# The strict causal mask of the second attention, moved from products on TensorE to selects on GpSimd

## The chip, the cores and the metric

The kernel runs on one core of a Trainium2 chip. The time is device time in microseconds (us) from start to end of one execution. TensorE (PE in the profile) multiplies, VectorE (DVE) and ScalarE (ACT) work elementwise, GpSimd (POOL) does small elementwise work and issues some DMAs, SyncE (SP) issues the loads of the weights. Each engine runs its own instructions in order and waits on semaphores for the others.

## The reference

A block of gated linear attention and an MLP come first, then a second block with stick-breaking attention (8 heads of 128) beside a gated linear recurrence. Sequence 256, width 2048, all in float32. The change concerns the attention of the second block:

```python
z = einsum(q_blk, k) * scale
mask = k_pos[None, :] < q_pos[:, None]
log_fail = where(mask, log_sigmoid(-z), 0.0)
after = cumsum(log_fail, reverse=True) - log_fail
log_w = log_sigmoid(z) + after
w = where(mask, exp(log_w), 0.0)
out = einsum(w, v)
```

With softplus(z) = -log_sigmoid(-z), the logarithm of a weight is z minus the softplus of this key and of all keys between it and the query.

## The kernel before

The weights of all projections lie in memory as 64 panels (`PANELS`, `t` from 0) of 2048 x 512. Each panel has 8 chunks (`c` from 0) of two 128-row tiles. SyncE loads chunk after chunk into a ring of four (`raw`), ScalarE rounds a chunk to `w_hi` (L775), VectorE subtracts for `w_lo` (L1092), and TensorE makes 12 products of 512 columns per chunk (L446, L447, L449). Behind its chunk each engine's code inserts the work of the rest of the block. That order is written out by hand: `after(t, c)` for TensorE, `before(t, c)` for ScalarE and VectorE, whose `before(t, c)` comes ahead of the split of the chunk that reuses the slot of chunk `c`. ScalarE's split waits until TensorE has used that chunk; VectorE's waits for ScalarE's.

The second attention takes panels 55 to 58 (the second panel of values, two of the attention's gate, the first of the recurrence's gate), two heads in each:

- after chunk 0, TensorE (`sb_logits`) writes the transposed logits of both heads into `aux`, keys on partitions, queries on 384 columns (L656 and L658). The two halves of the queries stand in swapped order, so columns 0 to 127 hold late queries with early keys, which no mask touches, and columns 128 to 383 the two blocks on the diagonal. One product of 256 columns per head (L661) adds there `neg_mask` (-2^100 where a key is not before its query) through the identity `ident_r` and signals `z_ready`.
- `before(t, 1)` and `before(t, 2)`, one head each: ScalarE makes ln(1 + exp(-|z|)) in three operations (L1034 to L1036), VectorE adds max(z, 0) (L1527, from PSUM), rounds the sum to `sp_hi` (L1530), and subtracts for `sp_lo` (L1531), which signals `sp_out`.
- after chunk 3, TensorE (`sb_breaks`) waits for `sp_out` of each head and subtracts the sums of the softplus with `below` (L671) and `neg_ones` (L675); `lw_ready`.
- `before(t, 4)`: ScalarE takes the exponential of both heads to `wts` (L1040); `w_out_s`.
- after chunk 5, TensorE (`sb_values`) multiplies by the values (L687, L688); VectorE copies the result out in `before(t, 6)`.

In panels 57 and 58 the previous panel was a gate: `before(t, 0)` of ScalarE then scales it and takes its tanh (L850, L852), with a load of the function table, and another load for the logarithm follows (L1029). In panel 57, `before(t, 3)` also multiplies a turned gate panel by the finished heads on VectorE (L1321, L1327) with roundings on ScalarE (L925). GpSimd builds constants at the start, issues eight DMAs and makes powers (L393), the last of them in panel 54; afterwards it has nothing to do.

Of the kernel before, what the change touches and what calls it, by code (L numbers as in the profile page):

```python
# [5 lines left out]
F32R = mybir.dt.float32r  # L6
ALU = mybir.AluOpType
ACT = mybir.ActivationFunctionType
AX = mybir.AxisListType

P = 128
# [83 lines left out]
def gated_block_kernel(nc, weights, x, x_turned, columns, w_gate_low, w_gate_up, gla_b_gate, gla_o_norm,  # L95
                       final_norm, q_norm_gain_2, k_norm_gain_2, lru_w_a_2, lru_w_x_2, out):
    ctx = ExitStack()
    with ctx:
        def sb(name, shape, dt=F32):
            return ctx.enter_context(nc.sbuf_tensor(name, shape, dt))  # L100

        def sem(name):
            return ctx.enter_context(nc.semaphore(name))
# [10 lines left out]
        stage = sb("stage", [P, 2, TT, N])  # L114
        ident = sb("ident", [P, P])
        suffix = sb("suffix", [P, P], F32R)
        ident_r = sb("ident_r", [P, P], F32R)
        below = sb("below", [P, P], F32R)
        neg_ones = sb("neg_ones", [P, P], F32R)
        neg_mask = sb("neg_mask", [P, P], F32R)  # L120
        neg_half = sb("neg_half", [P, 8])
        par = sb("par", [P, P])
        qk_gain = sb("qk_gain", [P, 4])
# [130 lines left out]
        kq_sq, kq_red = sem("kq_sq"), sem("kq_red")  # L254
        v2_act, v2_dve = sem("v2_act"), sem("v2_dve")
        z_ready, ln_out, sp_out = sem("z_ready"), sem("ln_out"), sem("sp_out")
        lw_ready, w_out_s, y_ready, y_out = sem("lw_ready"), sem("w_out_s"), sem("y_ready"), sem("y_out")
        prod_out = sem("prod_out")
        out_ready, half_done = sem("out_ready"), sem("half_done")
# [83 lines left out]
        @block.gpsimd  # L343
        def _(pool):
            steps = [0]

            def link(ins):
                steps[0] += 1
                ins.then_inc(pool_chain, 1)
                pool.wait_ge(pool_chain, steps[0])  # L350

            def triangle(m, value, op, base=0):

                link(pool.memset(m, value))
                link(pool.affine_select(out=m, in_=m, compare_op=op, fill=0.0, base=base,
                                        pattern=[[-1, P]], channel_multiplier=1))

            link(pool.memset(ident[:, :], 0.0))
            link(pool.affine_select(out=ident[:, :], in_=ident[:, :], compare_op=ALU.not_equal,
                                    fill=1.0, base=0, pattern=[[-1, P]], channel_multiplier=1))  # L360
            pool.memset(neg_half[:, :], -0.5).then_inc(consts, 1)
            link(pool.memset(gate_w[:, :, :].bitcast(F32), 0.0))
            link(pool.memset(g_low[:, :].bitcast(F32), 0.0))
            pool.memset(spans[:, :, :].bitcast(F32), 0.0).then_inc(consts, 1)
            triangle(draft[:, 2, :], 1.0 / 16, ALU.is_gt)
            link(pool.affine_select(out=draft[:, 2, 0:CHUNK], in_=draft[:, 2, 0:CHUNK],
                                    compare_op=ALU.is_ge, fill=0.0, base=CHUNK - 1,
                                    pattern=[[0, CHUNK]], channel_multiplier=-1))

            for t, p0, a, b in ((0, 64, 0, 1), (1, 64, 2, 3), (1, 0, 5, 7), (1, 64, 6, 7)):
                link(pool.memset(spans[p0:p0 + 64, t, a:b].bitcast(F32), 1.0 / 16))
            triangle(draft[:, 0, :], -1.0, ALU.is_ge)
            triangle(draft[:, 1, :], -2.0 ** 100, ALU.is_ge)
            pool.tensor_copy(suffix[:, :], draft[:, 2, :])
            pool.tensor_copy(ident_r[:, :], ident[:, :])
            pool.tensor_copy(below[:, :], draft[:, 0, :])
            pool.tensor_copy(neg_mask[:, :], draft[:, 1, :])
            pool.memset(neg_ones[:, :].bitcast(F32), -1.0).then_inc(consts, 1)  # L380
            pool.wait_ge(chunk_used, 3)
            pool.dma_start(w_up_gate, w_gate_up).then_inc(up_in, 16)
            pool.wait_ge(chunk_used, CH - 2)
            pool.dma_start(b_gate, gla_b_gate[0].partition_broadcast(P)).then_inc(bias_in, 16)
            pool.wait_ge(chunk_used, CH)
            pool.dma_start(qk_gain[:, 0:1], q_norm_gain_2[0].rearrange("(p a) -> p a", a=1)).then_inc(gain_in, 16)
            pool.dma_start(qk_gain[:, 1:2], k_norm_gain_2[0].rearrange("(p a) -> p a", a=1)).then_inc(gain_in, 16)
            pool.dma_start(o_gain[:, :], gla_o_norm[0].partition_broadcast(P)).then_inc(gain_in, 16)

            def power(i):  # L390
                pool.wait_ge(ms_ready, i + 1)
                w = ST_WIDTH[i]
                pool.tensor_tensor(rs[:, i, 0:w], ms[:, i, 0:w], neg_half[:, 0:w], ALU.pow)\  # L393
                    .then_inc(rs_ready, 1)

            pool.wait_ge(consts, 3)
            for i in range(ST_MLP):
                power(i)
            pool.wait_ge(chunk_used, CH * (FIRST_O + 1))
            pool.wait_ge(tp_lo, groups_before(FIRST_O + 1))  # L400
            pool.dma_start(fin_gain, final_norm.partition_broadcast(P)).then_inc(late_in, 16)
            pool.dma_start(lru_w[:, 0, :, :], lru_w_a_2[0].rearrange("g i j -> i g j")).then_inc(late_in, 16)
            pool.dma_start(lru_w[:, 1, :, :], lru_w_x_2[0].rearrange("g i j -> i g j")).then_inc(late_in, 16)
            for i in range(ST_MLP, ST_ALL):
                power(i)


        @block.tensor
        def _(pe):
# [236 lines left out]
            def sb_logits(h0):  # L646

                pair = (h0, h0 + 1)
                if h0 == 0:
                    pe.wait_ge(tp_hi, groups_before(55))  # L650
                    pe.wait_ge(tp_lo, groups_before(55))
                else:
                    pe.wait_ge(y_out, h0)
                for hd in pair:
                    b = aux[:, hd % 2, :]
                    pe.matmul(b[:, 0:S], k2_t[:, hd, 0:P], q2_t[:, hd, :], start=True, stop=False,  # L656
                              skip_group_check=True)
                    pe.matmul(b[:, S:S + P], k2_t[:, hd, P:S], q2_t[:, hd, 0:P], start=False, stop=False,  # L658
                              skip_group_check=True)
                for hd in pair:  # L660
                    pe.matmul(aux[:, hd % 2, P:S + P], ident_r[:, :],  # L661
                              neg_mask[:, :].unsqueeze(1).to_broadcast([P, 2, P]), start=False, stop=False,
                              skip_group_check=True).then_inc(z_ready, 1)

            def sb_breaks(h0):
# [12 lines left out]

            def sb_values(h0):
                for hd in (h0, h0 + 1):  # L680
                    pe.wait_ge(w_out_s, hd + 1)
                    pe.wait_ge(v2_act, hd // 4 + 1)
                    pe.wait_ge(v2_dve, hd // 4 + 1)
                    b = aux[:, hd % 2, :]
                    w = wts[:, hd % 2, :]
                    v = slice(hd * P, (hd + 1) * P)
                    pe.matmul(b[:, 0:S], v2[:, 0, v], w[:, 0:S], start=True, stop=False, skip_group_check=True)  # L687
                    pe.matmul(b[:, 0:P], v2[:, 1, v], w[:, S:S + P], start=False, stop=True,  # L688
                              skip_group_check=True).then_inc(y_ready, 1)
# [71 lines left out]
        def _(act):  # L761
# [51 lines left out]
            def before(t, c):  # L813
# [213 lines left out]
                if 55 <= t <= 58:  # L1027
                    if c == 1:
                        act.preload_act_table_set("natural_log_exp_and_others")  # L1029
                    if c in (1, 2):  # L1030
                        hd = 2 * (t - 55) + c - 1
                        act.wait_ge(z_ready, hd + 1)
                        e = soft[:, hd % 2, :]
                        link(act.activation(e, aux[:, hd % 2, 0:384], ACT.Abs))  # L1034
                        link(act.activation(e, e, ACT.Exp, scale=-1.0))
                        act.activation(e, e, ACT.Ln, bias=1.0).then_inc(ln_out, 1)  # L1036
                    if c == 4:
                        for hd in (2 * (t - 55), 2 * (t - 55) + 1):
                            act.wait_ge(lw_ready, hd + 1)
                            act.activation(wts[:, hd % 2, :], aux[:, hd % 2, 0:384], ACT.Exp)\  # L1040
                                .then_inc(w_out_s, 1)

            def run(t):
# [35 lines left out]
        def _(dve):  # L1079
# [86 lines left out]
            def before(t, c):  # L1166
# [354 lines left out]
                if 55 <= t <= 58:  # L1521
                    if c in (1, 2):
# [1 line left out]
                        dve.wait_ge(ln_out, hd + 1)  # L1524
                        i = hd % 2

                        link(dve.scalar_tensor_tensor(out=soft_sp[:, i, :], in0=aux[:, i, 0:384],  # L1527
                                                      scalar=0.0, in1=soft[:, i, :], op0=ALU.max,
                                                      op1=ALU.add))
                        link(dve.tensor_copy(sp_hi[:, i, :], soft_sp[:, i, :]))  # L1530
                        dve.tensor_tensor(sp_lo[:, i, :], soft_sp[:, i, :], sp_hi[:, i, :].bitcast(F32),  # L1531
                                          ALU.subtract).then_inc(sp_out, 1)
# [104 lines left out]
```

## Time and profile before

| | us |
|---|---|
| median of 3 runs (1415.68 to 1416.5) | 1416.39 |
| the profiled execution | 1415.32 |
| its span in the trace | 1413.5 |
| PE busy | 1407.3 |
| DVE busy | 867.0 |
| ACT busy | 730.9 |
| POOL busy | 26.4 |

The granted clock of TensorE was 1.0 of its full speed. A row of a timeline gives the start from the beginning of the span, the duration, the engine, the line of the kernel, the operation with output and inputs, and how often it stands in the row; in brackets the engine's idle time before it and what ended that. PEld is the load of weights for a product. Columns such as 128x384 are partitions by elements. The tiles `soft`, `soft_sp`, `wts` and others lie in one large tile, which the trace names `arena`; `aux` is part of `banks`. The ends of products are modelled, so their starts are the safer measure.

### The profile page before, as it was taken

To read this page: it belongs to the slowest core of one execution; us is meant where nothing else is said; L and a number is where in the kernel's file an instruction comes from. 1 tells how busy PE (TensorE), PEld (TensorE's weight loads), DVE (VectorE), ACT (ScalarE), POOL (GpSimd) and SP (SyncE) were. 2 spreads that over 40 slices of the span, in tenths; PEclk is the share of its full clock that TensorE was granted. 3 is DMA by queue.
4 is the path that set the end of the run, shared out by engine and by line. 5 is a ranking of instruction groups with operands and counts; after the bars stand their busy time and mean duration, and the time that the engine had idled before them with its cause. 6 is when DMAs were issued, how large, how long until landed. Compare 5 with 4: busy or idle time off the path is not lost. (4 is left out here: it accounts for less than half of the span.)

```text
span 1413.5 us, 17739 instructions
## 1 busy us (share of the span) xinstructions
PE 1407.3 (100%) x7208; PEld 1247.9 (88%) x7208; DVE 867.0 (61%) x917; ACT 730.9 (52%) x874; POOL 26.4 (2%) x46
## 2 busy tenths in 40 slices
PE   9999999999999999999999999999999999999999
PEld 7888888888899889998899888998888888888888
DVE  6766565665666555665556655565666786565654
ACT  7655555555554444454344443445564675666642
POOL 2000000000000000000000000000000001000000
PEclk9999999999999999999999999999999999999999
DMA  9544555566566666666666666665655556545573
GB/s 364 193 170 164 184 177 205 189 225 226 194 194 208 198 205 205 198 201 203 206 200 202 201 203 207 197 203 183 210 192 184 171 180 212 175 149 179 185 235 131
DMA packets 78272, 279.49 MB, mean 198 GB/s; under 512 B 8752, under 2 KB 9776, under 8 KB 77808
## 3 DMA queue, kind: packets, MB, share of 16 engines
q1 hardware_dynamic: 76176, 273.12, 58.4%
q0 software_dynamic: 864, 3.41, 0.7%
q10 hardware_dynamic: 1152, 1.84, 0.4%
q8 instruction: 57, 0.93, 0.3%
q14 instruction: 23, 0.19, 0.0%
HBM read 276.24 MB, written 2.10 MB: 197 GB/s over the span
## 5 line engine op out<-in xcount | busy, mean ns | idle before, releaser
L1092 DVE TENSOR_TENSOR w_lo<-raw,w_hi 128x1024 fp32r<-128x1024 f32 x508 | 619.7, 1224 | 496.6 <-ACT w_hi L775 492.2
L775 ACT ACTIVATE w_hi<-raw 128x1024 fp32r<-128x1024 f32 x508 | 534.7, 1056 | 621.7 <-PE banks L449 432.4
L446 PE MATMUL banks<-w_hi,xb 128*128 128x512 f32 x764 | 290.2, 380 | 0.0
L447 PE MATMUL banks<-w_lo,xb 128*128 128x512 f32 x764 | 289.6, 379 | 0.0
L449 PE MATMUL banks<-w_hi,xb 128*128 128x512 f32 x764 | 289.6, 379 | 0.0
L446 PE MATMUL banks<-w_hi,xa 128*128 128x512 f32 x752 | 288.3, 383 | 0.3 <-DVE w_lo L1092 0.2
L449 PE MATMUL banks<-w_hi,xa 128*128 128x512 f32 x752 | 285.0, 379 | 0.0
L447 PE MATMUL banks<-w_lo,xa 128*128 128x512 f32 x752 | 285.0, 379 | 0.0
L482 PE MATMUL banks<-xa,w_hi 128*128 128x512 f32 x1024 | 242.3, 379 | 0.0
L482 PEld LDWEIGHTS banks<-xa,w_hi 128*128 128x128 f32 x1024 | 184.3, 190 | 20.8
L449 PEld LDWEIGHTS banks<-w_hi,xb 128*128 128x128 f32 x764 | 144.4, 189 | 20.5
L447 PEld LDWEIGHTS banks<-w_lo,xb 128*128 128x128 f32 x764 | 144.4, 189 | 20.2
L446 PEld LDWEIGHTS banks<-w_hi,xb 128*128 128x128 f32 x764 | 144.4, 189 | 20.2
L446 PEld LDWEIGHTS banks<-w_hi,xa 128*128 128x128 f32 x752 | 142.2, 189 | 20.4 <-DVE w_lo L1092 1.1
L449 PEld LDWEIGHTS banks<-w_hi,xa 128*128 128x128 f32 x752 | 142.1, 189 | 20.2
L447 PEld LDWEIGHTS banks<-w_lo,xa 128*128 128x128 f32 x752 | 142.2, 189 | 19.1
L482 PEld LDWEIGHTS banks<-xa,w_lo 128*128 128x128 f32 x1024 | 134.2, 191 | 6.9
L482 PE MATMUL banks<-xa,w_lo 128*128 128x256 f32 x1024 | 134.9, 275 | 0.0
L393 POOL TENSOR_TENSOR rs<-ms,neg_half 128x2 f32<-128x2 f32 (+1 forms) x12 | 13.9, 1162 | 1114.0 <-DVE ms L1132 1114.0
L806 ACT ACTIVATE arena<-h 128x512 f32<-128x512 f32 (+1 forms) x26 | 18.9, 726 | 10.9 <-DVE h L1221 10.4
L1221 DVE SCALAR_TENSOR_TENSOR h<-banks,scl,h 128x512 f32<-128x512 f32 x32 | 22.5, 744 | 0.0
L1292 DVE TENSOR_TENSOR xb<-stage,xb 128x512 fp32r<-128x512 f32 x32 | 20.6, 685 | 0.0
(216 smaller groups left out, 646.5 us busy)
## 6 DMA issues: line engine op xcount, KB each, us to landing
raw<-in_weights SPq DMA_DIRECT2D x510, 512.0 KB, 4.0
h<-in_x SPq DMA_DIRECT2D x2, 1024.0 KB, 9.2
arena<-in_x_turned SPq DMA_DIRECT2D x6, 256.0 KB, 7.1
result<-stage ACTq DMA_DIRECT2D x6, 256.0 KB, 4.5
raw<-in_weights SPq DMA_DIRECT2D x4, 256.0 KB, 4.3
arena<-in_final_norm POOLq DMA_DIRECT2D x1, 1024.0 KB, 7.0
arena<-in_w_gate_up POOLq DMA_DIRECT2D x1, 512.0 KB, 7.1
arena<-in_gla_b_gate POOLq DMA_DIRECT2D x1, 512.0 KB, 8.4
```

What stands on the lines that cost most here:

```text
L393: pool.tensor_tensor(rs[:, i, 0:w], ms[:, i, 0:w], neg_half[:, 0:w], ALU.pow)\
L446: pe.matmul(o, xh[:, kt, xs], woven(w_hi, slot, k), start=kt == 0, stop=False)
L447: pe.matmul(o, xh[:, kt, xs], woven(w_lo, slot, k), start=False, stop=False)
L449: return pe.matmul(o, xl[:, kt, xs], woven(w_hi, slot, k), start=False, stop=kt == KT - 1 or ends)
L482: last = pe.matmul(banks[:, own + j, 0:width], w[:, slot, k, j * P:(j + 1) * P], xa[:, kt, 0:width // S, :].rearrange("p h (a b) -> p h b ...
L775: act.activation(w_hi[:, n % RING, :, :], raw[:, n % RING, :, :], ACT.Copy)\
L806: act.activation(junk_to, src, ACT.Square, accum_out=sums[:, col:col + 1])\
L1092: dve.tensor_tensor(w_lo[:, n % RING, :, :], raw[:, n % RING, :, :], w_hi[:, n % RING, :, :].bitcast(F32), ALU.subtract).then_inc(lo_ready, 1)
L1221: last = dve.scalar_tensor_tensor(out=hj[:, tt, :], in0=acc(q, tt), scalar=scl[:, RM2 + tt:RM2 + tt + 1], in1=hj[:, tt, :], op0=ALU.mult, ...
L1292: dve.tensor_tensor(xb_lo[:, k:k + 2, :], stage_u(b, g), xb_hi[:, k:k + 2, :].bitcast(F32), ALU.subtract).then_inc(tp_lo, 1)
```

## The change

The mask products and their two constants go. The last logits' product of each head signals `z_ready`. GpSimd instead puts zeros by `affine_select` into columns 128 to 383 of the softplus (`soft_sp`) between VectorE's sum and its rounding, and of the weights (`wts`) between ScalarE's exponential and TensorE's values. Three semaphores are new: `sp_sum`, `sp_kept`, `w_kept`. ScalarE takes the weights as exp(-|x|) in two operations instead of exp(x) in one.

```diff
--- before.py
+++ after.py
@@ -114,10 +114,8 @@
         stage = sb("stage", [P, 2, TT, N])
         ident = sb("ident", [P, P])
         suffix = sb("suffix", [P, P], F32R)
-        ident_r = sb("ident_r", [P, P], F32R)
         below = sb("below", [P, P], F32R)
         neg_ones = sb("neg_ones", [P, P], F32R)
-        neg_mask = sb("neg_mask", [P, P], F32R)
         neg_half = sb("neg_half", [P, 8])
         par = sb("par", [P, P])
         qk_gain = sb("qk_gain", [P, 4])
@@ -254,6 +252,7 @@
         kq_sq, kq_red = sem("kq_sq"), sem("kq_red")
         v2_act, v2_dve = sem("v2_act"), sem("v2_dve")
         z_ready, ln_out, sp_out = sem("z_ready"), sem("ln_out"), sem("sp_out")
+        sp_sum, sp_kept, w_kept = sem("sp_sum"), sem("sp_kept"), sem("w_kept")
         lw_ready, w_out_s, y_ready, y_out = sem("lw_ready"), sem("w_out_s"), sem("y_ready"), sem("y_out")
         prod_out = sem("prod_out")
         out_ready, half_done = sem("out_ready"), sem("half_done")
@@ -372,11 +371,8 @@
             for t, p0, a, b in ((0, 64, 0, 1), (1, 64, 2, 3), (1, 0, 5, 7), (1, 64, 6, 7)):
                 link(pool.memset(spans[p0:p0 + 64, t, a:b].bitcast(F32), 1.0 / 16))
             triangle(draft[:, 0, :], -1.0, ALU.is_ge)
-            triangle(draft[:, 1, :], -2.0 ** 100, ALU.is_ge)
             pool.tensor_copy(suffix[:, :], draft[:, 2, :])
-            pool.tensor_copy(ident_r[:, :], ident[:, :])
             pool.tensor_copy(below[:, :], draft[:, 0, :])
-            pool.tensor_copy(neg_mask[:, :], draft[:, 1, :])
             pool.memset(neg_ones[:, :].bitcast(F32), -1.0).then_inc(consts, 1)
             pool.wait_ge(chunk_used, 3)
             pool.dma_start(w_up_gate, w_gate_up).then_inc(up_in, 16)
@@ -403,6 +399,20 @@
             pool.dma_start(lru_w[:, 1, :, :], lru_w_x_2[0].rearrange("g i j -> i g j")).then_inc(late_in, 16)
             for i in range(ST_MLP, ST_ALL):
                 power(i)
+
+            def keep_earlier(m):
+
+                m = m[:, P:384].rearrange("p (n t) -> p n t", t=P)
+                return pool.affine_select(out=m, in_=m, compare_op=ALU.is_gt, fill=0.0, base=0,
+                                          pattern=[[0, 2], [1, P]], channel_multiplier=-1)
+
+            for h0 in range(0, SH, 2):
+                for hd in (h0, h0 + 1):
+                    pool.wait_ge(sp_sum, hd + 1)
+                    keep_earlier(soft_sp[:, hd % 2, :]).then_inc(sp_kept, 1)
+                for hd in (h0, h0 + 1):
+                    pool.wait_ge(w_out_s, hd + 1)
+                    keep_earlier(wts[:, hd % 2, :]).then_inc(w_kept, 1)
 
 
         @block.tensor
@@ -656,10 +666,6 @@
                     pe.matmul(b[:, 0:S], k2_t[:, hd, 0:P], q2_t[:, hd, :], start=True, stop=False,
                               skip_group_check=True)
                     pe.matmul(b[:, S:S + P], k2_t[:, hd, P:S], q2_t[:, hd, 0:P], start=False, stop=False,
-                              skip_group_check=True)
-                for hd in pair:
-                    pe.matmul(aux[:, hd % 2, P:S + P], ident_r[:, :],
-                              neg_mask[:, :].unsqueeze(1).to_broadcast([P, 2, P]), start=False, stop=False,
                               skip_group_check=True).then_inc(z_ready, 1)
 
             def sb_breaks(h0):
@@ -678,7 +684,7 @@
 
             def sb_values(h0):
                 for hd in (h0, h0 + 1):
-                    pe.wait_ge(w_out_s, hd + 1)
+                    pe.wait_ge(w_kept, hd + 1)
                     pe.wait_ge(v2_act, hd // 4 + 1)
                     pe.wait_ge(v2_dve, hd // 4 + 1)
                     b = aux[:, hd % 2, :]
@@ -1037,7 +1043,9 @@
                     if c == 4:
                         for hd in (2 * (t - 55), 2 * (t - 55) + 1):
                             act.wait_ge(lw_ready, hd + 1)
-                            act.activation(wts[:, hd % 2, :], aux[:, hd % 2, 0:384], ACT.Exp)\
+                            w = wts[:, hd % 2, :]
+                            link(act.activation(w, aux[:, hd % 2, 0:384], ACT.Abs))
+                            act.activation(w, w, ACT.Exp, scale=-1.0)\
                                 .then_inc(w_out_s, 1)
 
             def run(t):
@@ -1524,9 +1532,10 @@
                         dve.wait_ge(ln_out, hd + 1)
                         i = hd % 2
 
-                        link(dve.scalar_tensor_tensor(out=soft_sp[:, i, :], in0=aux[:, i, 0:384],
-                                                      scalar=0.0, in1=soft[:, i, :], op0=ALU.max,
-                                                      op1=ALU.add))
+                        dve.scalar_tensor_tensor(out=soft_sp[:, i, :], in0=aux[:, i, 0:384], scalar=0.0,
+                                                 in1=soft[:, i, :], op0=ALU.max, op1=ALU.add)\
+                            .then_inc(sp_sum, 1)
+                        dve.wait_ge(sp_kept, hd + 1)
                         link(dve.tensor_copy(sp_hi[:, i, :], soft_sp[:, i, :]))
                         dve.tensor_tensor(sp_lo[:, i, :], soft_sp[:, i, :], sp_hi[:, i, :].bitcast(F32),
                                           ALU.subtract).then_inc(sp_out, 1)
```

TensorE after chunk 0 of panel 55, before (L656 and L658 are the logits' products, L446 begins chunk 1):

```order
4101 L656 MATMUL banks<-arena 128x256
4102 L658 MATMUL banks<-arena 128x128
4103 L656 MATMUL banks<-arena 128x256
4104 L658 MATMUL banks<-arena 128x128
4105 L661 MATMUL banks<-neg_mask,ident_r 128x256 x2
4106 L446 MATMUL banks<-w_hi,xa 128x512
4107 L447 MATMUL banks<-w_lo,xa 128x512
```

and in the changed kernel, where the same lines are L666, L668 and L456:

```order
4101 L666 MATMUL banks<-arena 128x256
4102 L668 MATMUL banks<-arena 128x128
4103 L666 MATMUL banks<-arena 128x256
4104 L668 MATMUL banks<-arena 128x128
4105 L456 MATMUL banks<-w_hi,xa 128x512
4106 L457 MATMUL banks<-w_lo,xa 128x512
```

The two mask products are gone, nothing stands in their place.

VectorE from chunk 0 to chunk 2 of panel 57, before, with the semaphores that each instruction waits for (`dve_chain` is VectorE's own):

```order
500 L1527 SCALAR_TENSOR_TENSOR arena<-banks,arena 128x384 [waits ln_out]
501 L1530 CAST sp_hi<-arena 128x384 [waits dve_chain]
502 L1531 TENSOR_TENSOR sp_lo<-arena,sp_hi 128x384 [waits dve_chain]
503 L1092 TENSOR_TENSOR w_lo<-raw,w_hi 128x1024 [waits hi_ready]
504 L1527 SCALAR_TENSOR_TENSOR arena<-banks,arena 128x384 [waits ln_out]
505 L1530 CAST sp_hi<-arena 128x384 [waits dve_chain]
506 L1531 TENSOR_TENSOR sp_lo<-arena,sp_hi 128x384 [waits dve_chain]
```

and changed:

```order
500 L1535 SCALAR_TENSOR_TENSOR arena<-banks,arena 128x384 [waits ln_out]
501 L1539 CAST sp_hi<-arena 128x384 [waits sp_kept]
502 L1540 TENSOR_TENSOR sp_lo<-arena,sp_hi 128x384 [waits dve_chain]
503 L1100 TENSOR_TENSOR w_lo<-raw,w_hi 128x1024 [waits hi_ready]
504 L1535 SCALAR_TENSOR_TENSOR arena<-banks,arena 128x384 [waits ln_out]
505 L1539 CAST sp_hi<-arena 128x384 [waits sp_kept]
506 L1540 TENSOR_TENSOR sp_lo<-arena,sp_hi 128x384 [waits dve_chain]
```

The order is the same; the rounding of each head (L1530, now L1539) waits for GpSimd instead of VectorE's own sum.

ScalarE in panel 57, from the second head's logarithm to the splits behind the exponentials, before (L1040 is the exponential):

```order
348 L1036 ACTIVATE arena<-arena 128x384
349 L775 ACTIVATE w_hi<-raw 128x1024
350 L925 ACTIVATE xb<-arena 128x2x256 x2
351 L775 ACTIVATE w_hi<-raw 128x1024
352 L1040 ACTIVATE arena<-banks 128x384 x2
353 L775 ACTIVATE w_hi<-raw 128x1024 x4
```

and changed (L1047 takes the magnitude, L1048 the exponential):

```order
354 L1042 ACTIVATE arena<-arena 128x384
355 L781 ACTIVATE w_hi<-raw 128x1024
356 L931 ACTIVATE xb<-arena 128x2x256 x2
357 L781 ACTIVATE w_hi<-raw 128x1024
358 L1047 ACTIVATE arena<-banks 128x384
359 L1048 ACTIVATE arena<-arena 128x384
360 L1047 ACTIVATE arena<-banks 128x384
361 L1048 ACTIVATE arena<-arena 128x384
362 L781 ACTIVATE w_hi<-raw 128x1024 x4
```

Two operations have become four, ahead of four splits of weights.

## Rows read from the trace of the kernel before

**Rows 1.** The page's part 1: busy us, share, instructions of each engine.
```profile
PE 1407.3 (100%) x7208; PEld 1247.9 (88%) x7208; DVE 867.0 (61%) x917; ACT 730.9 (52%) x874; POOL 26.4 (2%) x46
```

**Rows 2.** Timeline of the weight loads, panels 57 and 58; in brackets idle before, and releaser.
```profile
1266.29 0.19 PEld L671 LDWEIGHTS banks<-sp_hi,below 128*128 128x128 f32 x1 [0.43 <-DVE sp_lo L1531]
...
1292.27 0.19 PEld L671 LDWEIGHTS banks<-sp_hi,below 128*128 128x128 f32 x1 [0.43 <-DVE sp_lo L1531]
```

**Rows 3.** Timeline of PE, panel 55 (start us, us, what).
```profile
1207.14 0.39 PE L658 MATMUL banks<-arena 128*128 128x128 f32 x2
1207.28 0.48 PE L661 MATMUL banks<-neg_mask,ident_r 128*128 128x256 f32 x2
...
1207.81 0.38 PE L447 MATMUL banks<-w_lo,xa 128*128 128x512 f32 x1
...
1222.77 0.39 PE L688 MATMUL banks<-arena 128*128 128x128 f32 x2
...
1223.21 0.38 PE L447 MATMUL banks<-w_lo,xa 128*128 128x512 f32 x1
```

**Rows 4.** Timeline of DVE, panel 55.
```profile
1210.31 0.56 DVE L1527 SCALAR_TENSOR_TENSOR arena<-banks,arena 128x384 f32<-128x384 f32 x1 [1.68 <-ACT arena L1036]
1210.90 0.36 DVE L1530 CAST sp_hi<-arena 128x384 fp32r<-128x384 f32 x1
...
1211.77 1.22 DVE L1092 TENSOR_TENSOR w_lo<-raw,w_hi 128x1024 fp32r<-128x1024 f32 x1
1213.02 0.56 DVE L1527 SCALAR_TENSOR_TENSOR arena<-banks,arena 128x384 f32<-128x384 f32 x1
...
1214.01 0.56 DVE L1531 TENSOR_TENSOR sp_lo<-arena,sp_hi 128x384 fp32r<-128x384 f32 x1
```

**Rows 5.** Timeline of DVE, panel 57.
```profile
1263.56 1.22 DVE L1092 TENSOR_TENSOR w_lo<-raw,w_hi 128x1024 fp32r<-128x1024 f32 x1
1264.70 0.55 DVE L1527 SCALAR_TENSOR_TENSOR arena<-banks,arena 128x384 f32<-128x384 f32 x1
```

**Rows 6.** Timeline of POOL, start of the program.
```profile
3.32 0.29 POOL L355 TENSOR_SCALAR_AFFINE_SELECT arena<-arena 128x128 f32<-128x128 f32 x1
3.68 0.24 POOL L366 TENSOR_SCALAR_AFFINE_SELECT arena<-arena 128x64 f32<-128x64 f32 x1
...
4.86 0.79 POOL L355 TENSOR_SCALAR_AFFINE_SELECT arena<-arena 128x128 f32<-128x128 f32 x1
```

**Rows 7.** Timeline of DVE, start of the program.
```profile
4.80 0.69 DVE L1546 TENSOR_TENSOR w_lo<-raw,w_hi 128x512 fp32r<-128x512 f32 x1 [4.80 <-ACT w_hi L1054]
```

**Rows 8.** The page's part 5, DVE's split of half as many columns.
```profile
L1292 DVE TENSOR_TENSOR xb<-stage,xb 128x512 fp32r<-128x512 f32 x32 | 20.6, 685 | 0.0
```

**Rows 9.** Timeline of all engines, a power on POOL in the second block.
```profile
1126.45 0.17 DVE L1132 TENSOR_SCALAR ms<-sums 128x8 f32<-128x8 f32 x1
...
1126.70 2.54 POOL L393 TENSOR_TENSOR rs<-ms,neg_half 128x8 f32<-128x8 f32 x1 [61.56 <-DVE ms L1132]
...
1129.28 1.23 DVE L1518 TENSOR_TENSOR stage<-stage,rs 128x1024 f32<-128x1024 f32 x1 [1.53 <-POOL rs L393]
```

**Rows 10.** Timeline of ACT, panel 55.
```profile
1211.41 0.47 ACT L1034 ACTIVATE arena<-banks 128x384 f32<-128x384 f32 x1
1211.91 0.52 ACT L1035 ACTIVATE arena<-arena 128x384 f32<-128x384 f32 x1
1212.47 0.52 ACT L1036 ACTIVATE arena<-arena 128x384 f32<-128x384 f32 x1
```

**Rows 11.** Timeline of the weight loads, panel 55.
```profile
1215.55 0.19 PEld L671 LDWEIGHTS banks<-sp_hi,below 128*128 128x128 f32 x1
```

**Rows 12.** Timeline of ACT, panel 57.
```profile
1269.14 1.04 ACT L775 ACTIVATE w_hi<-raw 128x1024 fp32r<-128x1024 f32 x1
1270.09 0.85 ACT L1040 ACTIVATE arena<-banks 128x384 f32<-128x384 f32 x2
```

**Rows 13.** Timeline of the weight loads, values' products in panel 57.
```profile
1272.92 0.30 PEld L687 LDWEIGHTS banks<-arena 128*128 128x128 f32 x2
```

## The prediction

> **What bounds the kernel now.** I read the page's busy shares first: TensorE is busy for 1407.3 of 1413.5 us [rows 1], so only what shortens TensorE's own work, or makes it wait, can move the end. Next I read the table of waits over the second attention, which runs in panels 55 to 58, and the weight loads behind it. TensorE stands still there only at the second head's products with `below`, in panels 57 and 58, 0.43 us each time, and VectorE's low half of the softplus (`sp_lo`) releases it [rows 2]. In panels 55 and 56 the same chain arrives in time. So the question is not what a mask product costs but how late the softplus chain becomes. I call the four times two heads pair 1 (panel 55) to pair 4 (panel 58).
>
> **What is removed from TensorE.** Eight products of `neg_mask`, two in each pair. Their own durations overlap, so I go by starts. With them, from the last L658 (1207.14) to L447 (1207.81) it is 0.67 us. After the values' products, which have the same shapes and nothing like the mask behind them, it is 0.44 us (1222.77 to 1223.21) [rows 3]. A pair saves 0.23 us, four pairs 0.92 us. That is what is won if nothing comes later.
>
> **What is added to the softplus chain.** On VectorE the sum (L1527) used to be followed by the rounding (L1530) after 0.59 us, 1210.31 to 1210.90 [rows 4]. Now a select on GpSimd of 128x256 stands between them, twice in each pair. VectorE works in order: behind its wait for `sp_kept` stand the rounding, the rest, the next split of weights and the second head's sum. So the second head's `sp_lo` is later by the first select and by the second, wherever VectorE has no idle time between the heads. In panel 57 it has none: the split (1263.56) is followed by the second sum after 1.14 us (1264.70) [rows 5].
>
> The select itself: 128x128 took 0.29 us and 128x64 took 0.24 us with VectorE at rest [rows 6]. That is 0.05 us for 64 columns, so 256 columns come to 0.29 + 0.10 = 0.39 us; I round up to 0.40, since only two widths carry the slope. Bounds: 0.29 us, the price of half the columns, below (it can't be negative, VectorE stands and waits for it), and 0.79 us above, the one select of 128x128 that ran beside VectorE's split [rows 6, 7]. GpSimd is the one that gives way there, since that split took 0.69 us, as the 32 others of its shape did on average [rows 8]. I am near the lower bound because during the softplus selects VectorE has nothing to run.
>
> In the Trainium skill, GPSIMD Engine Reference, section "Key points", the two engines share their SBUF interfaces and collide when VectorE has two SBUF inputs. The 0.79 us against 0.29 us agree. By that rule the softplus selects stay quick, and only those of the weights can meet a split.
>
> The hops: from VectorE's end to GpSimd's start 1126.62 to 1126.70, 0.08 us; back 1129.24 to 1129.28, 0.04 us [rows 9]. They replace the 0.03 us from the sum's end (1210.87) to the rounding. So one select lengthens the chain by X = 0.40 + 0.08 + 0.04 - 0.03 = 0.49 us.
>
> **Pairs 1 and 2.** ScalarE's logarithm for head two ended at 1212.99 [rows 10] and held back its sum at 1213.02, while VectorE could have begun 1.14 us after 1211.77, at 1212.91 [rows 4, 5]. With the select of head one it is VectorE that is late: the sum starts at 1212.91 + X. (ScalarE comes no later, its split waits for a TensorE that is 0.23 us earlier.) The rest starts 0.99 us and one X after the sum (0.99 from 1213.02 to 1214.01), lasts 0.56 us, and TensorE needs 0.05 us to react (third pair: 1264.70 + 0.98 + 0.56 = 1266.24, weights loaded from 1266.29 [rows 2]). That is 1214.51 + 2X = 1215.49. TensorE used to load there at 1215.55 [rows 11] and now comes at 1215.32. It waits 0.17 us, and the pair keeps 0.23 - 0.17 = 0.06 us. Pair 2 repeats these rows. Together: -0.12 us.
>
> **Pairs 3 and 4.** TensorE already waits, so the chain alone sets when it goes on: the tanh of the gate panel and two table loads stand ahead of it on ScalarE, and none of it waits for the mask products. The 0.23 us saved only turn into a longer wait, and the whole 2X = 0.98 us is lost, in each of them. Together: +1.96 us.
>
> **The second set of selects.** The exponential of the weights becomes two operations on ScalarE, then a select. Two exponentials took 0.85 us from 1270.09 in panel 57, the tightest of the four [rows 12]. Afterwards they start 0.98 us later, 1271.07, and four operations at a pitch of 0.50 us (magnitude to exponential, 1211.41 to 1211.91 [rows 10]) end at 1273.09; hop, select and hop give 1273.61. TensorE wants the second head's weights from 1272.92 [rows 13], later by the same 0.98: 1273.90. Hidden under chunks 4 and 5, with 0.29 us left. With the 0.56 us pitch of the later steps the margin is 0.11 us. In the other pairs nothing holds ScalarE before the exponentials, and two chunks of some 2.7 us (1407.3 us over 512 chunks [rows 1]) cover the 2.5 us of four operations, hops and select. Cost: nothing. If that cover goes, it is at most 0.4 us, since 0.79 for the select and the 0.56 pitch overrun 1273.90 by 0.28 us.
>
> **What lies aside.** Four operations of GpSimd's start-up go (a fill, a select, two copies that make `ident_r` and `neg_mask`); nothing on TensorE waits for them. VectorE's splits in panels 55 to 58 and with them SyncE's loads move back by up to 1 us, but they fill slots that are read four chunks, some 11 us, later. GpSimd's own queue holds only these selects by then. Cost: nothing.
>
> **The sum.** 1.96 - 0.12 = 1.84 us, or as a formula 8X - 2.08, as long as X is over 0.405 us. The profiled execution took 1415.32 us for a span of 1413.5, so it would take 1417.16. The median of the runs shown lies 1.07 us above that execution, which gives 1418.2 us. A change under 0.2% (2.8 us) can't be told from none in this kernel, so I forecast slower, but not measurably.
>
> **Rivals.**
> Slow select. A select of 256 columns with its two-part pattern costs 0.51 to 0.79 us, whatever VectorE does. For it: the two selects of one size in rows 6 differ by a factor of 2.7, and the slope rests on two widths. Against: the power shows hops of 0.08 and 0.04 us, and quiet selects grow by only 0.8 ns a column. At 0.65 us X is 0.74, the sum 8 x 0.74 - 2.08 = 3.8 us: 1420.2 us. At 0.79 it is 5.0 us, 1421.3 us. Chance 20%.
> A rate in the Trainium skill points there too: GPSIMD Engine Reference, section "Performance pitfalls for Q7 kernels", gives compare-and-select bodies 2.03 cycles an element unless unrolled, 1.03 if unrolled. At the page's 1.2 GHz the slope of the quiet rows, 0.77 ns a column, fits 1.03. By 2.03 my estimate from that page is 0.51 us for the select, X = 0.60 and +2.7 us: 1419.1 us.
> The weights come late. In panel 57 the margin of 0.29 us is used up by ScalarE's pitch and a disturbed select, and TensorE waits a second time. For it: the margin is the smallest found. Against: VectorE has no split to do at that moment, its next one waits for ScalarE. It adds 0.3 to 0.4 us to 1.84: 1418.6 us. Chance 10%.
> Not slower. The start-up speeds up: VectorE and TensorE depend on each other's first splits there, GpSimd ran selects and copies beside them, and part of those go. It decides from 1.84 us won there. If three of VectorE's splits had been held up by their own length, 0.69 us each, 2.1 us would be won: 1416.1 us. Against: VectorE's split beside a select took 0.69 us, no longer than alone [rows 7, 8]. Chance 4%.
> My forecast, a select of 0.29 to 0.50 us, has the remaining 66%; its own range is +1.0 us (X = 0.38: pairs 1 and 2 then keep their 0.23 each, 4 x 0.38 - 0.46) to +2.6 us.
>
> **Range and chances.** The range goes from 1416.4, which leaves the low end 1 us for the spread of medians, to 1420.6, past the middle of the slow select; outside lie its far end and the start-up. Faster by over 0.2%: 2%. Within 0.2%: the forecast, the late weights and the lower end of the slow select, 75%. Slower by over 0.2%: the rest of the slow select and some of the late weights with it, 23%.
>
> **What would show it.** In the profile of the changed kernel: no products of a mask; 16 selects on GpSimd, the softplus ones near 0.40 us; sum to rounding on VectorE 1.08 us instead of 0.59. TensorE's waits for `sp_lo` rise from 0.9 us in two places to 3.6 us in four (0.17, 0.17, 1.64, 1.64, where 1.64 = 0.43 + 0.23 + 0.98). No wait before the values' products. I am wrong if the selects take over 0.5 us, if TensorE waits for the weights, or if pairs 1 and 2 show no wait while 3 and 4 do not grow.

## The result and the profile after

| | us |
|---|---|
| before, median of 20 runs (1415.06 to 1416.58) | 1415.78 |
| changed, median of 20 runs (1416.93 to 1418.61) | 1417.71 |
| ratio, 95% interval | 1.0013 [1.0007, 1.0019] |
| the profiled execution, and its span | 1417.85, 1416.1 |

The change costs 1.93 us, 1.0 to 2.7 us by the interval. TensorE is busy as long as before (1407.6 against 1407.3 us), in a longer span:

```profile
PE 1407.6 (99%) x7200; PEld 1247.7 (88%) x7200; DVE 866.6 (61%) x917; ACT 734.6 (52%) x882; POOL 31.3 (2%) x58
```

Two lines of the table of waits, from 1200 to 1300 us, that the change has altered (who waited for whom, us in total, times, longest):

```profile
DVE sp_hi L1539 <- POOL arena L406: 4.1, 8, 0.5
...
PEld banks L677 <- DVE sp_lo L1540: 3.3, 2, 1.6
```

VectorE now waits eight times for a select, and the wait for `sp_lo` in panels 57 and 58, 0.43 us each in [rows 2], has grown. In panels 55 and 56 the table lists no wait, but the weight loads show a short one. In panel 55 of the kernel before, the second head's load came 0.18 us after the load ahead of it, at 1215.55 [rows 11], and the next chunk began 0.84 us behind that:

```profile
1215.37 0.19 PEld L671 LDWEIGHTS banks<-sp_lo,below 128*128 128x128 f32 x1
...
1216.39 0.19 PEld L446 LDWEIGHTS banks<-w_hi,xa 128*128 128x128 f32 x1
```

Changed, it would come at 1216.26 and comes at 1216.41, 0.15 us late. The last two rows are panels 57 and 58:

```profile
1216.08 0.19 PEld L677 LDWEIGHTS banks<-sp_lo,below 128*128 128x128 f32 x1
1216.41 0.19 PEld L677 LDWEIGHTS banks<-sp_hi,below 128*128 128x128 f32 x1
...
1217.20 0.19 PEld L456 LDWEIGHTS banks<-w_hi,xa 128*128 128x128 f32 x1
...
1267.91 0.19 PEld L677 LDWEIGHTS banks<-sp_hi,below 128*128 128x128 f32 x1 [1.62 <-DVE sp_lo L1540]
...
1294.85 0.19 PEld L677 LDWEIGHTS banks<-sp_hi,below 128*128 128x128 f32 x1 [1.63 <-DVE sp_lo L1540]
```

VectorE in panel 57, the first head's sum before, which with [rows 5] gives the distance of the heads:

```profile
1262.10 0.56 DVE L1527 SCALAR_TENSOR_TENSOR arena<-banks,arena 128x384 f32<-128x384 f32 x1 [1.69 <-ACT arena L1036]
```

and changed:

```profile
1262.77 0.56 DVE L1535 SCALAR_TENSOR_TENSOR arena<-banks,arena 128x384 f32<-128x384 f32 x1 [1.69 <-ACT arena L1042]
1263.84 0.36 DVE L1539 CAST sp_hi<-arena 128x384 fp32r<-128x384 f32 x1 [0.51 <-POOL arena L406]
...
1265.84 0.55 DVE L1535 SCALAR_TENSOR_TENSOR arena<-banks,arena 128x384 f32<-128x384 f32 x1
1266.90 0.36 DVE L1539 CAST sp_hi<-arena 128x384 fp32r<-128x384 f32 x1 [0.51 <-POOL arena L406]
1267.30 0.56 DVE L1540 TENSOR_TENSOR sp_lo<-arena,sp_hi 128x384 fp32r<-128x384 f32 x1
```

From sum to rounding it is 1.07 us, 1262.77 to 1263.84, instead of the 0.59 us of [rows 4]: X = 0.48. Between the two sums lie 3.07 us, where the heads of the kernel before were 2.60 us apart (the sum at 1262.10 there, and 1264.70 in [rows 5]), and the second select comes on top.

GpSimd in panel 57, two selects of the softplus, then two of the weights:

```profile
1263.40 0.41 POOL L406 TENSOR_SCALAR_AFFINE_SELECT arena<-arena 128x256 f32<-128x256 f32 x1 [19.08 <-DVE arena L1535]
1266.46 0.41 POOL L406 TENSOR_SCALAR_AFFINE_SELECT arena<-arena 128x256 f32<-128x256 f32 x1 [2.66 <-DVE arena L1535]
1272.81 0.52 POOL L406 TENSOR_SCALAR_AFFINE_SELECT arena<-arena 128x256 f32<-128x256 f32 x1 [5.94 <-ACT arena L1048]
1273.74 0.41 POOL L406 TENSOR_SCALAR_AFFINE_SELECT arena<-arena 128x256 f32<-128x256 f32 x1 [0.42 <-ACT arena L1048]
```

The softplus selects take 0.41 us, all eight. Of the weights' selects the first of each pair takes 0.52 to 0.54 us and the second 0.41; in panel 57 a split of VectorE (1271.83 to 1273.06) runs beside the first, which is the effect of [rows 6, 7] in small.

ScalarE's magnitudes and exponentials in panel 57, and behind them the load for the second head's values' product, against [rows 12, 13]:

```profile
1272.22 0.52 ACT L1048 ACTIVATE arena<-arena 128x384 f32<-128x384 f32 x1
1272.65 0.47 ACT L1047 ACTIVATE arena<-banks 128x384 f32<-128x384 f32 x1
1273.15 0.52 ACT L1048 ACTIVATE arena<-arena 128x384 f32<-128x384 f32 x1
```

```profile
1274.54 0.30 PEld L693 LDWEIGHTS banks<-arena 128*128 128x128 f32 x2
```

The last exponential ends at 1273.67, the select at 1274.15, the load comes at 1274.54 and waits for nothing.

How long a panel takes shows best in the first load of the logits' products in panels 55 to 58, then the turn of a panel at 1334 us, well behind the attention. Before:

```profile
1205.84 0.41 PEld L656 LDWEIGHTS banks<-arena 128*128 128x128 f32 x2
...
1230.55 0.41 PEld L656 LDWEIGHTS banks<-arena 128*128 128x128 f32 x2
...
1255.27 0.41 PEld L656 LDWEIGHTS banks<-arena 128*128 128x128 f32 x2
...
1281.24 0.41 PEld L656 LDWEIGHTS banks<-arena 128*128 128x128 f32 x2
...
1334.11 1.01 PEld L527 LDWEIGHTS banks<-ident,stage 128*128 128x128 f32 x8
```

Changed:

```profile
1206.79 0.41 PEld L666 LDWEIGHTS banks<-arena 128*128 128x128 f32 x2
...
1231.36 0.41 PEld L666 LDWEIGHTS banks<-arena 128*128 128x128 f32 x2
...
1255.92 0.41 PEld L666 LDWEIGHTS banks<-arena 128*128 128x128 f32 x2
...
1282.86 0.41 PEld L666 LDWEIGHTS banks<-arena 128*128 128x128 f32 x2
...
1336.69 1.01 PEld L537 LDWEIGHTS banks<-ident,stage 128*128 128x128 f32 x8
```

Panels 55 to 57 took 24.71, 24.72 and 25.97 us and take 24.57, 24.56 and 26.94 us. From the first row to the last it was 128.27 us and is 129.90: 1.63 us more, of which about -0.15 us each in panels 55 and 56 and +0.96 us each in 57 and 58. The spans of the two profiled executions differ by 2.6 us; the rest of it is that the changed kernel's execution was already 0.95 us late at the first row. That lateness began here, a wait of 4.58 us for weights where the other execution waited 3.36 us at 30.19:

```profile
31.17 1.06 ACT L781 ACTIVATE w_hi<-raw 128x1024 fp32r<-128x1024 f32 x1 [4.58 <-DMA raw<-in_weights]
```

Whether that comes from the change is one of the questions below.

### The profile page after: what moved, and what is told of

It is laid out like the page before. It is cut to its first block and busy times, and to the rows that moved or that the text cites. A ratio compares the mean times of both kernels' runs of the same rounds, so it can differ in the third digit from the quotient of the medians.

```text
span 1416.1 us, 17743 instructions
## 1 busy us (share of the span) xinstructions
PE 1407.6 (99%) x7200; PEld 1247.7 (88%) x7200; DVE 866.6 (61%) x917; ACT 734.6 (52%) x882; POOL 31.3 (2%) x58
## 3 DMA queue, kind: packets, MB, share of 16 engines
q10 hardware_dynamic: 1152, 1.84, 0.4%
## 5 line engine op out<-in xcount | busy, mean ns | idle before, releaser
L456 PE MATMUL banks<-w_hi,xb 128*128 128x512 f32 x764 | 290.2, 380 | 0.0
L456 PE MATMUL banks<-w_hi,xa 128*128 128x512 f32 x752 | 288.8, 384 | 1.3 <-DVE w_lo L1100 1.3
L456 PEld LDWEIGHTS banks<-w_hi,xb 128*128 128x128 f32 x764 | 144.4, 189 | 20.2
L456 PEld LDWEIGHTS banks<-w_hi,xa 128*128 128x128 f32 x752 | 142.2, 189 | 22.0 <-DVE w_lo L1100 2.3
```

The source lines that it names most:

```text
L456: pe.matmul(o, xh[:, kt, xs], woven(w_hi, slot, k), start=kt == 0, stop=False)
```

## The experiments

"In the panels" is the distance between the two rows named above (128.27 us before) in the kernel's profiled execution. It leaves the start-up out, which varied by 1.2 us over all the profiles.

| kernel | median us (runs) | before, same chip | difference | ratio, 95% interval | in the panels |
|---|---|---|---|---|---|
| changed | 1417.71 (20) | 1415.78 | +1.93 | [1.0007, 1.0019] | +1.63 |
| no mask at all | 1415.26 (11) | 1415.85 | -0.59 | [0.9986, 1.0004] | -0.44 |
| selects of the weights only | 1415.45 (11) | 1415.85 | -0.40 | [0.9988, 1.0006] | -0.45 |
| selects of the softplus only | 1417.54 (11) | 1415.85 | +1.69 | [1.0004, 1.0021] | +1.60 |
| softplus selects twice | 1422.87 (5) | 1415.85 | +7.02 | [1.0038, 1.0064] | +5.42 |
| constants kept | 1417.40 (11) | 1415.84 | +1.56 | [1.0001, 1.0018] | +1.63 |
| shifted in 57 and 58, selects | 1414.27 (11) | 1415.84 | -1.57 | [0.9981, 0.9999] | -1.65 |
| shifted in 57 and 58, products | 1415.01 (11) | 1415.84 | -0.83 | [0.9984, 1.0002] | -0.86 |
| shifted in all four, selects | 1413.78 (11) | 1415.64 | -1.86 | [0.9978, 0.9996] | -1.80 |
| rounding behind the split | 1417.04 (11) | 1415.64 | +1.40 | [1.0000, 1.0018] | +1.21 |
| second select twice | 1419.76 (6) | 1415.64 | +4.12 | [1.0020, 1.0043] | +5.20 |

**What the products cost.** From the kernel before:

```diff
-                              skip_group_check=True)
-                for hd in pair:
-                    pe.matmul(aux[:, hd % 2, P:S + P], ident_r[:, :],
-                              neg_mask[:, :].unsqueeze(1).to_broadcast([P, 2, P]), start=False, stop=False,
                               skip_group_check=True).then_inc(z_ready, 1)
```

> The kernel before with the eight mask products left out and nothing in their place (the strict causal mask is left out of the computation). Chain theory: TensorE saves 0.23 to 0.24 us a pair, but in panels 57 and 58 the softplus chain alone sets when it goes on, so the saving only lengthens the wait there, 0.43 to 0.67 us. The time falls by 0.5 us, not by 0.9. Rival, the saving counts everywhere: -0.9 us, and the waits stay 0.43 us. The places in the trace tell these apart more surely than the medians.

-0.59 us, and the first loads of the logits in panels 55 to 58 are:

```profile
1206.93 0.41 PEld L656 LDWEIGHTS banks<-arena 128*128 128x128 f32 x2
...
1231.41 0.41 PEld L656 LDWEIGHTS banks<-arena 128*128 128x128 f32 x2
...
1255.90 0.41 PEld L656 LDWEIGHTS banks<-arena 128*128 128x128 f32 x2
...
1281.89 0.41 PEld L656 LDWEIGHTS banks<-arena 128*128 128x128 f32 x2
```

Panels 55 and 56 are 0.23 us shorter, panel 57 takes 25.99 us as before (25.97). Its wait grew from 0.43 to 0.68 us. The saving counts only where the chain is in time. The interval of the ratio alone would not have told 0.5 from 0.9 us; the panels do.

**Which selects cost.** From the changed kernel, the softplus selects taken out:

```diff
-                for hd in (h0, h0 + 1):
-                    pool.wait_ge(sp_sum, hd + 1)
-                    keep_earlier(soft_sp[:, hd % 2, :]).then_inc(sp_kept, 1)
...
-                        dve.wait_ge(sp_kept, hd + 1)
```

> The changed kernel without the selects in the softplus (masked entries then count in the sums of the softplus), the selects of the weights and the two-step exponential kept. Chain theory: all the loss goes, the time is that of the kernel before less 0.5 us, waits for sp_lo 0.67 us in panels 57 and 58 alone, none before the values' products. Rival, the side of the weights costs too: the time stays at or above the kernel before, with a wait before the values' products. Rival, start-up: the loss stays, since the constants are gone here as well.

and the selects of the weights taken out:

```diff
-                for hd in (h0, h0 + 1):
-                    pool.wait_ge(w_out_s, hd + 1)
-                    keep_earlier(wts[:, hd % 2, :]).then_inc(w_kept, 1)
...
-                    pe.wait_ge(w_kept, hd + 1)
+                    pe.wait_ge(w_out_s, hd + 1)
```

> The changed kernel without the selects of the weights (masked weights are then not zero), all else kept, the two-step exponential too. Chain theory: the time of the changed kernel, within 0.2 us of it in the attention's panels, so 1.6 to 1.9 us above the kernel before. Rival, the side of the weights carries part of the loss: at least 0.5 us below the changed kernel.

Without the softplus selects the whole loss is gone, and what is left equals the kernel without any mask (-0.45 and -0.44 us in the panels), though the selects of the weights and the two-step exponential are still there and the constants are gone. Without the weights' selects it stays (+1.60 against +1.63). So the second set of selects and the longer exponential are hidden, and neither they nor the missing constants carry the loss.

**The slope.**

```diff
+                    link(keep_earlier(soft_sp[:, hd % 2, :]))
                     keep_earlier(soft_sp[:, hd % 2, :]).then_inc(sp_kept, 1)
```

> The changed kernel with each softplus select made twice, one after the other. The chain grows by one more select and GpSimd's own hop, 0.41 + 0.07 = 0.48 us a head. Chain theory: the sum is 8X - 2.08 with X = 0.96, 5.6 us above the kernel before (3.8 us above the changed kernel), every wait for sp_lo longer by 0.96 us. Rival, one select a pair is hidden: only half as much, 1.9 us above the changed kernel.

The waits, from 1200 to 1320 us:

```profile
DVE sp_hi L1540 <- POOL arena L406: 7.9, 8, 1.0
...
PEld banks L678 <- DVE sp_lo L1541: 7.3, 4, 2.6
```

In the panels +5.42 us, 3.79 us above the changed kernel, where 8 x 0.48 = 3.8 us were expected. The median rose by 5.1 us, though (7.02 less 1.93), and three of its five runs lay at 1422.9 to 1424.4 us. That excess is followed up below.

**The start-up.** The changed kernel with these lines of the kernel before, and the two tiles that they fill:

```diff
+            triangle(draft[:, 1, :], -2.0 ** 100, ALU.is_ge)
...
+            pool.tensor_copy(ident_r[:, :], ident[:, :])
...
+            pool.tensor_copy(neg_mask[:, :], draft[:, 1, :])
```

> The changed kernel with the start-up of the kernel before: GpSimd still makes the two constants of the mask product, which nothing reads. Chain theory: no difference to the changed kernel, 1.6 to 1.9 us above the kernel before. Rival, start-up: the changed kernel's profiled execution was already 0.96 us late at 1100 us, after one load of weights that came later near 30 us; if the missing work on GpSimd brings that about, this kernel lies 0.7 to 1.0 us above the kernel before only, and its trace reaches the attention 0.96 us earlier.

+1.56 us by the medians, 0.4 us less than the changed kernel, which these intervals can't tell from nothing; +1.63 us in the panels, exactly the same. Its profiled execution reached the attention at 1205.89, but the ones without the constants did so anywhere from 1205.81 to 1207.01, and the kernel without mask, which still made them, at 1206.93. The lateness near 30 us varies from execution to execution. The two difference columns of the table narrow it: for the six kernels without the constants and without doubled selects, the medians' difference lies 0.11 us above that of the panels on average (-0.06 to 0.30), for the three that make the constants 0.06 us below (-0.15 to 0.03). That some 0.2 us comes from the start-up is thus not excluded, and not shown.

**The consumer moved.** The products with the softplus sums and all that follows them come one chunk later in panels 57 and 58, first in the changed kernel, then in the kernel before; VectorE's copies move in the code ahead of the product with the gate, which reads them:

```diff
-                    if c == 3:
+                    if c == 3 + (t >= 57):
                         sb_breaks(h0)
-                    if c == 5:
+                    if c == 5 + (t >= 57):
                         sb_values(h0)
...
-                    if c == 4:
+                    if c == 4 + (t >= 57):
                         for hd in (2 * (t - 55), 2 * (t - 55) + 1):
                             act.wait_ge(lw_ready, hd + 1)
...
-                    if c == 6:
+                if 55 <= t <= 58 and c == 6 + (t >= 57):
...
```

> The changed kernel with TensorE's products for the softplus sums, the exponentials, the values' products and the copies one chunk (2.6 us) later in panels 57 and 58, everything computed. Chain theory: the waits of 1.62 us in these two panels go; against the kernel before each of them wins 0.43 + 0.23 us, panels 55 and 56 keep 0.15 us each as in the changed kernel: 1.6 us below the kernel before, 3.3 us below the changed kernel. Rival, the wait comes back one step later (the values' products, or the logits of panel 58, wait for late weights or copies): at most 1 us below the changed kernel.

> The kernel before, mask products kept, with the same shift by one chunk in panels 57 and 58, everything computed. Chain theory: only its own two waits of 0.43 us go, 0.9 us below the kernel before, so it stays 0.7 us above the shifted kernel with selects. Rival: no difference to the kernel before, the waits move elsewhere.

-1.57 and -0.83 us. TensorE has no wait for `sp_lo` in either. With the chain off the path, selects beat products by 0.74 us (0.79 in the panels). The eight products take 0.92 us, of which panels 55 and 56, not shifted here, give back some 0.16 us. The shift alone is worth 0.8 to 0.9 us, since the kernel before had two waits of its own.

The same with c == 4, 5, 6 and 7 in all four panels:

> The changed kernel with the shift by one chunk in all four panels, everything computed. Chain theory: the waits of 0.16 us in panels 55 and 56 go too (their length from logits to logits falls from 24.57 to 24.48 us, as without any mask); 0.2 us below the kernel shifted in two panels, 1.8 us below the kernel before. Rival, the copies at chunk 7 now hold up the logits of the next panel: those panels grow again by 0.1 us or more.

-1.86 us, the lowest median here; in the panels it is 0.15 us below the shift in two panels, a step too small for the medians to tell. The first loads of the logits in panels 55 and 56:

```profile
1206.06 0.41 PEld L666 LDWEIGHTS banks<-arena 128*128 128x128 f32 x2
...
1230.55 0.41 PEld L666 LDWEIGHTS banks<-arena 128*128 128x128 f32 x2
```

24.49 us, as without a mask.

**The order on VectorE.** The rounding and the rest of head one move behind the split of weights, into `before(t, 2)`:

```diff
+                        if c == 2:
+                            round_softplus(hd - 1)
                         dve.wait_ge(ln_out, hd + 1)
...
+                        if c == 2:
+                            round_softplus(hd)
```

> The changed kernel, everything computed, but VectorE splits the weights of the slot first and rounds the first head's softplus behind that, so that its first select runs beside other work. Theory one, the first select is hidden: 0.5 us less in each of panels 57 and 58, 1.0 us and more below the changed kernel. Theory two, that split itself waits for ScalarE's rounding of the weights, which starts only behind the first head's logarithm and ends 0.91 us after VectorE's sum began: split 0.96, rounding 2.10, second sum 2.97 us after the first sum instead of 3.08, so 0.1 us less in each panel, hardly to be measured.

VectorE in panel 57:

```profile
1262.26 0.56 DVE L1544 SCALAR_TENSOR_TENSOR arena<-banks,arena 128x384 f32<-128x384 f32 x1 [1.69 <-ACT arena L1042]
1263.21 1.22 DVE L1100 TENSOR_TENSOR w_lo<-raw,w_hi 128x1024 fp32r<-128x1024 f32 x1 [0.39 <-ACT w_hi L781]
...
1265.22 0.55 DVE L1544 SCALAR_TENSOR_TENSOR arena<-banks,arena 128x384 f32<-128x384 f32 x1
1266.28 0.36 DVE L1533 CAST sp_hi<-arena 128x384 fp32r<-128x384 f32 x1 [0.51 <-POOL arena L406]
```

The split waits 0.39 us for ScalarE, as theory two has it, and starts 0.95 us after the sum; the second sum comes 2.96 us after the first instead of 3.07. The loss falls from 1.63 to 1.21 us in the panels, 0.07 to 0.14 in each. The medians can't tell that. Reordering on VectorE hides little, because ScalarE's order stands behind it.

**The excess.**

```diff
+                    if hd % 2:
+                        link(keep_earlier(soft_sp[:, 1, :]))
                     keep_earlier(soft_sp[:, hd % 2, :]).then_inc(sp_kept, 1)
```

> The changed kernel with the second select made twice for the second head of each pair alone, everything computed. Chain theory: 0.48 us more in each of the four panels, 1.9 us above the changed kernel, half of what doubling both heads' selects did in the panels (3.8 us there by the trace). If doubling selects also costs outside these panels (the median of that kernel rose by 5.2 us, 1.4 us more than its panels show), this one lies 2.6 us above.

+4.12 us, 2.2 us above the changed kernel's difference, with three runs at 1418.8 to 1419.05 us and three at 1420.5 to 1421.8. The profile was taken from the slower three. TensorE in panel 57:

```profile
1266.24 0.34 PE L679 MATMUL banks<-sp_lo,below 128*128 128x384 f32 x1
1268.36 0.44 PE L679 MATMUL banks<-sp_hi,below 128*128 128x384 f32 x1 [1.78 <-DVE sp_lo L1542]
...
1269.21 0.69 PE L458 MATMUL banks<-w_hi,xa 128*128 128x512 f32 x1
1269.69 0.63 PE L459 MATMUL banks<-w_lo,xa 128*128 128x512 f32 x1
...
1272.25 0.59 PE L459 MATMUL banks<-w_lo,xa 128*128 128x512 f32 x1
1272.67 0.38 PE L461 MATMUL banks<-w_hi,xa 128*128 128x512 f32 x1
1272.89 0.38 PE L458 MATMUL banks<-w_hi,xa 128*128 128x512 f32 x1
```

and the busy times in slices around it (us, then PE, PEld, DVE, ACT, POOL busy, the granted clock, DMA):

```profile
1264.00:1268.00 4.00, 2.58 (x13) 2.00 (x11) 2.95 (x6) 2.04 (x4) 0.81 (x2) 1.00 0.27 85
1268.00:1272.00 4.00, 3.64 (x13) 3.10 (x14) 3.90 (x6) 1.92 (x3) 0.00 (x0) 0.66 0.49 164
1272.00:1276.00 4.00, 4.00 (x19) 3.42 (x18) 2.16 (x3) 3.00 (x6) 0.93 (x2) 0.92 0.41 127
```

Behind a wait of 1.78 us the starts of 512-column products lie 0.43 us apart instead of 0.215, from 1269.21 to 1272.25, and the granted clock falls to 0.66 in the slice. From 1269.5 to 1272.5 it is half:

```profile
1269.50:1272.50 3.00, 3.00 (x8) 2.37 (x8) 2.65 (x5) 2.42 (x4) 0.00 (x0) 0.50 0.52 169
```

TensorE is at 1.2 GHz there, at 2.4 GHz before and after; at 1268.5 to 1269.0, when it had gone on working, it still had 1.00. Eight products at 0.21 us more are 1.7 us. This panel took 29.09 us, 2.15 above the changed kernel's 26.94, of which 0.48 is the select. The other panels grew by 0.46 to 0.48 us. Less the 1.67 us of the clock, the panels grew by 1.90 us over the changed kernel, half of the 3.79 us of the full doubling, as the chain theory says, and the excess in this execution is TensorE's clock.

The mean granted clock of each execution, recorded beside its time, points the same way for the others. Here the three slower ones had 0.999 and the three faster ones 1.000. With both selects doubled, the fastest (1421.88 us, the profiled one, with the full clock behind waits of 2.3 us) had 1.000, those at 1422.48 and 1422.87 had 0.999, and those at 1424.33 and 1424.35 had 0.998. Every execution of the other kernels had 1.000. Where the clock fell in the executions without a profile is not shown.

## Why the prediction was right

The forecast was 1418.2 us, slower but within 0.2%; the medians give 1417.71 us and +1.93 us where the sum was +1.84. The time is 0.5 us below the forecast because the forecast started from the median of three runs, 1416.39 us, and that of twenty is 1415.78.

- **A select of 0.40 us and hops of 0.08 and 0.04 us.** 0.41 us, and X = 0.48 instead of 0.49. The slope over two widths at the start of the program was enough. The 0.51 us estimated from the rate of 2.03 cycles an element (the Trainium skill, GPSIMD Engine Reference, section "Performance pitfalls for Q7 kernels") did not come about. By the rate of 1.03 of the same section the same estimate is 0.40 us, with which the 0.41 us agree.
- **Two selects per pair add up.** Held, by the slope of the doubled selects: +0.95 us in a pair for two more, +0.47 for one.
- **Pairs 1 and 2: 0.06 us won each.** It was 0.15 us. The wait is 0.15 us where 0.17 was expected, and the sum overlooked that after this short stall the following products start closer together (0.79 us from the second head's load to the next chunk, 1216.41 to 1217.20, where it was 0.84). A term mis-sized by 0.09 us, twice, and the largest miss of the sum.
- **Pairs 3 and 4: the saving is swallowed and 0.98 us lost each.** 0.96 us each, with waits of 1.62 and 1.63 us where 1.64 was forecast. The kernel without any mask shows the swallowing by itself.
- **The weights' side is hidden with 0.29 us left.** It was 0.35 us (1274.15 to 1274.54, less the hop of 0.04 us that the forecast counted), and taking the selects out changed nothing. The reason given, that VectorE has no split to do at that moment, held only for the second head's select; the first head's met one and took 0.52 us.
- **The start-up costs nothing.** Not contradicted; what remains open is some 0.2 us.

The sum in the trace was thus 1.63 us, not 1.84. The medians' 1.93 us lies 0.3 us above the trace's, inside the interval; that it comes closer to 1.84 than the trace does is luck. What the prediction had right is the mechanism.

The slow select fell with its 0.41 us, the late weights with the missing wait, and the quicker start-up with the constants put back: that changed no panel, and the time hardly.

## What to carry to other kernels

When work moves off the busiest engine, look first at the waits that this engine already has: where it waits for the chain to which the work is added, the saving buys nothing there and each added step counts in full, also the step of the neighbour that shares an in-order engine. Here the cure was to let the consumer come one chunk later, which turned +1.9 us into -1.9 us, though some 0.9 us of that the same shift gives without the change. And changes of a microsecond in a kernel of 1.4 ms are read from distances within a trace, not from spans, whose start-up moves by as much.

## What the runs showed of the hardware that was not expected

A wait of TensorE of 1.78 us in panel 57 was followed by some 3.4 us at 1.2 GHz in one profiled execution. The wait of 1.76 us in panel 58 of the same execution was not, nor were waits of 1.3 us (the changed kernel) and 2.3 us (the doubled selects) in the other profiles. So a stall can cost its own length again, and not each time. By the recorded mean clocks, the clock fell somewhere in 3 of 6 executions with the second select doubled and in 4 of 5 with both doubled, and in none of the 20 of the changed kernel. That the longer wait brings it about is thus likely; no run varied the wait alone. The scatter of the runs grew with it, from 1.7 us (1416.93 to 1418.61) to 3.0 us (1418.8 to 1421.78). The spacing of 0.43 us fits the 426.7 ns that the Trainium skill gives in TensorE: Matmul & The Clock Gate, section "Wait — 56ns, not 53.3ns?", for products of 512 columns at the lower clock.
